# Gate and up projections of a conv-gated feed-forward as Strassen block products, with the down projection as a second phase

## What was changed

The gate (and then the up) projection of two feature tiles is taken as a 2 x 2 product of blocks: output features in two tiles of 128, input features in two halves of 512, and tokens in two sets of 544 (columns 0 to 271 and 544 to 815 in one, the rest in the other). Seven block products in the manner of Strassen stand in for eight. Each is a combination of weight quarters (added by POOL, high part by ACT, low part by POOL, in a ring of seven) times a combination of activation blocks (made once per layer and kept in SBUF), in 24 matmuls of 272 columns; DVE and ACT put the products together. The activation combinations are begun while the memory attention's output projection runs, which now also writes the residual to HBM and scales it in place. Finished hidden tiles are written to HBM as they are made. The down projection starts when all 22 are there, in three parts of 7, 8 and 7 tiles of 8 chunks each, and reads them and the residual back. The loops over chunks are written out. The last two of the six tiles that were prepared ahead for the next layer's input projection are no longer prepared ahead.

```diff
-PART = 6
+HALF = T // 4
+PAIRS = FT
+PARTS = ((0, 7), (7, 8), (15, 7))
...
-    run(g.project, w_o[0], (g.HH, g.HL), 4, 8, To(residual=True, squares=True), then=_gate_and_up(g, io, l, 0, PART), lead=Lead([OUT[:, h, :] for h in range(HEADS)]),
-        loads=_conv_loads(g, io, l), next_lead=_ffn_lead(g))
...
+    def project_out_and_mix():
...
+                for c in range(KT):
...
+                    sp.wait_ge(free.sem, free.at(c + 1))
+                    sp.dma_start(io["yT"][c * P:(c + 1) * P, :], X[:, c, :]).then_inc(moved[c].sem, 16)
...
+                for c in range(KT):
+                    act.wait_ge(free.sem, free.at(c + 1))
+                    if c < KT - 1:
+                        act.activation(g.SQ[1], X[:, c, :], ACT.Square).then_inc(squared.sem, 1)
+                    if c < 4:
+                        act.activation(_mixed(g, 0, 0, c), _halved(X[:, c, :], 0), ACT.Copy, scale=gain(c)).then_inc(lifted.sem, 1)
+                        act.wait_ge(summed.sem, summed.at(c + 1))
+                        act.activation(_mixed(g, 1, 0, c), _mix_sum(g, 1, c), ACT.Copy, scale=gain(c)).then_inc(lifted.sem, 1)
+                    if c == 2:
+                        act.wait_ge(added.sem, added.at(1))
+                        _raise_combo(act, g, 0, 0).then_inc(raised.sem, 1)
+                    if c:
+                        act.wait_ge(moved[c - 1].sem, moved[c - 1].at(16))
+                        act.wait_ge(lowered.sem, lowered.at(2 * min(c, 4)))
+                        act.activation(X[:, c - 1, :], X[:, c - 1, :], ACT.Copy, scale=gain(c - 1)).then_inc(scaled.sem, 1)
+                    if c >= 5:
+                        j = c - 5
+                        for b in (2, 3):
+                            act.wait_ge(summed.sem, summed.at(4 + 2 * j + b - 1))
+                            act.activation(_mixed(g, b, 0, j), _mix_sum(g, b, j), ACT.Copy).then_inc(lifted.sem, 1)
...
+                for c in range(KT):
+                    g.onto_residual(dve, c, c % 2, 0, c < KT - 1)
+                    if c < 4:
+                        lo, total = _mixed(g, 0, 1, c), _mix_sum(g, 1, c)
+                        dve.tensor_tensor(total, _halved(X[:, c, :], 0), _halved(X[:, c, :], 1), ALU.add).then_inc(summed.sem, 1)
+                        dve.wait_ge(lifted.sem, lifted.at(2 * c + 1))
+                        dve.scalar_tensor_tensor(lo, _halved(X[:, c, :], 0), gain(c), _mixed(g, 0, 0, c).bitcast(F32), ALU.mult, ALU.subtract).then_inc(lowered.sem, 1)
+                        dve.wait_ge(lifted.sem, lifted.at(2 * c + 2))
+                        dve.scalar_tensor_tensor(_mixed(g, 1, 1, c), total, gain(c), _mixed(g, 1, 0, c).bitcast(F32), ALU.mult, ALU.subtract).then_inc(lowered.sem, 1)
+                    if c >= 5:
+                        j = c - 5
+                        dve.wait_ge(scaled.sem, scaled.at(c))
+                        _mix_halves(dve, g, 2, j).then_inc(summed.sem, 1)
+                        _mix_halves(dve, g, 3, j).then_inc(summed.sem, 1)
+                        for b in (2, 3):
+                            dve.wait_ge(lifted.sem, lifted.at(8 + 2 * j + b - 1))
+                            _lower_mixed(dve, g, b, j).then_inc(lowered.sem, 1)
...
+def _pair(io, l, p):
+    w = (io["ffn_w_gate"], io["ffn_w_up"])[p % 2][l]
+    return w.rearrange("(k p) n -> p k n", p=P)[:, :, (p // 2) * 2 * P:(p // 2 + 1) * 2 * P]
+COMBOS = ((1, 0, 1, 1, ALU.add), (1, 0, 0, 0, ALU.subtract), (0, 0), (1, 1), (0, 0, 0, 1, ALU.add), (0, 0, 1, 1, ALU.add), (0, 1, 1, 1, ALU.subtract))
+def _quarter(raw, n, k):
+    return raw[:, 4 * k:4 * k + 4, n * P:(n + 1) * P]
+def _combo_source(g, p, m):
+    if len(COMBOS[m]) == 2:
+        return _quarter(g.PAIR_RAW[p % 2], *COMBOS[m])
+    return g.COMBO_SUM[m]
+def _add_combo(nc, g, p, m):
+    raw = g.PAIR_RAW[p % 2]
+    n0, k0, n1, k1, op = COMBOS[m]
+    return nc.gpsimd.tensor_tensor(g.COMBO_SUM[m], _quarter(raw, n0, k0), _quarter(raw, n1, k1), op)
+def _raise_combo(act, g, p, m):
+    return act.activation(g.RING[m][0], _combo_source(g, p, m), ACT.Copy)
+def _lower_combo(nc, g, p, m):
+    return nc.gpsimd.tensor_tensor(g.RING[m][1], _combo_source(g, p, m), g.RING[m][0].bitcast(F32), ALU.subtract)
+def _halved(v, h):
+    return v.rearrange("p (r h i) -> p r h i", h=2, i=HALF)[:, :, h, :]
+def _mixed(g, b, part, j):
+    return g.MIX[b][part][:, j, :].rearrange("p (r i) -> p r i", i=HALF)
+def _mix_sum(g, b, j):
+    return g.MIX_SUM[b][:, j, :].rearrange("p (r i) -> p r i", i=HALF)
+MIXES = {2: (0, 1, 4, 1, ALU.subtract), 3: (4, 0, 0, 0, ALU.subtract), 5: (0, 0, 4, 1, ALU.add), 6: (4, 0, 4, 1, ALU.add)}
+def _mix_halves(dve, g, b, j):
+    k0, h0, k1, h1, op = MIXES[b]
+    return dve.tensor_tensor(_mix_sum(g, b, j), _halved(g.X[:, k0 + j, :], h0), _halved(g.X[:, k1 + j, :], h1), op)
+def _lower_mixed(dve, g, b, j):
+    lo = _mixed(g, b, 1, j)
+    src = _halved(g.X[:, 4 + j, :], 1) if b == 4 else _mix_sum(g, b, j)
+    return dve.tensor_tensor(lo, src, _mixed(g, b, 0, j).bitcast(F32), ALU.subtract)
-                    g.products(pe, (g.HH, g.HL), KT, 2 * tiles, SPANS, None if first else tile_halved, o=o_hidden, summed_within=not first, order=None if first else lead.order)
-                    g.products(pe, (g.HIDH, g.HIDL), tiles, 8, SPANS, tile_made, o=o_down)
...
+                for p in range(2, PAIRS):
+                    sp.wait_ge(made.sem, made.at(7 * (p - 1)))
+                    sp.dma_start(g.PAIR_RAW[p % 2], _pair(io, l, p)).then_inc(pair_in[p % 2].sem, 16)
+                    if p % 2 == 0 and p >= 4:
+                        sp.wait_ge(finished.sem, finished.at(p - 2))
+                        for f in (p - 4, p - 3):
+                            sp.dma_start(hidden[f * P:(f + 1) * P, :], CONV[f % 2]).then_inc(stored_h.sem, 16)
...
+                def add(n):
+                    p, m = n // 7, n % 7
+                    if n >= LAST or len(COMBOS[m]) == 2:
+                        return
+                    if m == 0:
+                        pool.wait_ge(pair_in[p % 2].sem, pair_in[p % 2].at(16 * (p // 2 + 1)))
+                    if p:
+                        pool.wait_ge(whole.sem, whole.at(n - 6))
+                    _add_combo(nc, g, p, m).then_inc(added.sem, 1)
+                add(1)
+                for n in range(1, LAST):
+                    add(n + 1)
+                    pool.wait_ge(raised.sem, raised.at(n + 1))
+                    _lower_combo(nc, g, n // 7, n % 7).then_inc(made.sem, 1)
+                for c in range(DOWN):
+                    pool.wait_ge(w_loaded[c % 2].sem, w_loaded[c % 2].at(16 * (c // 2 + 1)))
+                    if c == 0:
+                        pool.wait_ge(whole.sem, whole.at(LAST - 1))
+                    elif c == 1:
+                        pool.wait_ge(whole.sem, whole.at(LAST))
+                    else:
+                        pool.wait_ge(full.sem, full.at(c - 1))
+                    g.halve(nc.gpsimd, c % 2, down(c)[1])
...
+                def product(n):
+                    p, m = n // 7, n % 7
+                    pe.wait_ge(made.sem, made.at(n + 1))
+                    if n == 3:
+                        pe.wait_ge(rooted.sem, rooted.at(1))
+                    if p == 0 and m >= 2:
+                        pe.wait_ge(lowered.sem, lowered.at((15, 16, 20, 24, 28)[m - 2]))
+                    if n >= 4:
+                        q, k = (n - 4) // 7, (n - 4) % 7
+                        if k < 3:
+                            pe.wait_ge(copied.sem, copied.at(3 * q + k + 1))
+                        else:
+                            pe.wait_ge(drained.sem, drained.at(4 * q + k - 2))
+                    out = bank_pair(n)
+                    (wh, wl), (xh, xl) = g.RING[m], g.MIX[m]
+                    for r in range(2):
+                        a = slice(r * HALF, (r + 1) * HALF)
+                        for k in range(4):
+                            last = g.pass_of(pe, out[:, r, :], (wh[:, k, :], wl[:, k, :]), (xh[:, k, a], xl[:, k, a]), k, 4)
+                    last.then_inc(whole.sem, 1)
+                for n in range(LAST):
+                    product(n)
+                    if n == 1:
+                        sum_squares()
+                for c in range(DOWN):
+                    first, tiles = PARTS[c // 8]
+                    hi, lo = g.slot(g.WHI[c % 2], tiles), g.slot(g.WLO[c % 2], tiles)
+                    pe.wait_ge(w_split.sem, w_split.at(c + 1))
+                    if c < 2:
+                        pe.wait_ge(drained.sem, drained.at(4 * PAIRS - 2 + c))
+                    else:
+                        pe.wait_ge(free.sem, free.at(c - 1))
+                    if c % 8 == 0:
+                        for k in range(tiles):
+                            pe.wait_ge(tile_ready.sem, tile_ready.at(first + k + 1))
+                            xh, xl, _ = tile_of(first + k)
+                            for n, (a, m) in enumerate(SPANS):
```

(190 more changed lines are left out.)

340 lines of the change are left out of this document (239 added, 101 removed).

## What the kernel has to compute

```
def _conv_ffn(h, c0, w_gate, w_up, conv_w, conv_b, w_down):   # h = rms_norm(x) * gain
    L = h.shape[1]
    g = h @ w_gate                       # (tokens, 1024) @ (1024, 2816)
    u = h @ w_up
    gg = jnp.concatenate([c0.astype(g.dtype), g], axis=1)
    c = conv_b + sum(gg[:, j:j + L] * conv_w[j] for j in range(CONV_W))   # CONV_W = 3
    y = (jax.nn.gelu(c, approximate=False) * u).astype(h.dtype) @ w_down
    return y, gg[:, L:]
```

## Baseline

| what | value |
| --- | --- |
| time, median of 3 runs | 3130.72 us (3117.26 to 3131.22) |
| profiled execution, span | 3118.9 us |
| PE busy | 2997.3 us (96%), 18267 matmuls |
| PE weight loads busy | 2869.0 us (92%) |
| DVE busy | 1534.2 us (49%) |
| ACT busy | 529.9 us (17%) |
| POOL busy | 1046.7 us (34%) |
| DMA | 175.97 MB, mean 56 GB/s |

### Its profile

The page is one execution under the profiler, slowest core; times in us unless marked ns, Lnnn a source line. Parts: engine busy times, 40 slices in busy tenths (PEclk is TensorE's granted clock), DMA queues, the critical chain, the costliest instruction groups (busy, mean ns, idle before and its releaser), DMA issues. The chain is left out here.

```text
span 3118.9 us, 43873 instructions
## 1 busy us (share of the span) xinstructions
PE 2997.3 (96%) x18267; PEld 2869.0 (92%) x18267; DVE 1534.2 (49%) x1878; ACT 529.9 (17%) x852; POOL 1046.7 (34%) x524
## 2 busy tenths in 40 slices
PE   7999999899999999999999998999999999999999
PEld 6989898799999999999998995698789999999999
DVE  4165734466436346256254536535456525446253
ACT  3101412630000000002111023702530000000000
POOL 3312432034344344343321232333034344344343
PEclk9989999999999999999998998899999999999999
DMA  3111222411111111112211120031411111111112
GB/s 126 42 42 51 80 61 61 137 52 45 39 49 45 42 47 42 46 41 73 80 34 35 35 83 16 29 97 55 142 51 41 42 47 47 41 47 44 44 44 84
DMA packets 274644, 175.97 MB, mean 56 GB/s; under 512 B 15390, under 2 KB 261534, under 8 KB 274526
## 3 DMA queue, kind: packets, MB, share of 16 engines
q1 hardware_dynamic: 265502, 169.83, 18.0%
q10 hardware_dynamic: 9024, 4.46, 0.5%
HBM read 158.00 MB, written 16.27 MB: 56 GB/s over the span
## 5 line engine op out<-in xcount | busy, mean ns | idle before, releaser
L329 PE MATMUL psum<-moving_hi,w_hi 128*128 128x384 f32 (+1 forms) x3888 | 1290.5, 332 | 45.8 <-DVE moving_lo L346 17.8
L331 PE MATMUL psum<-moving_hi,w_lo 128*128 128x384 f32 (+1 forms) x3888 | 1279.5, 329 | 0.0
L330 PE MATMUL psum<-moving_lo,w_hi 128*128 128x384 f32 (+1 forms) x3888 | 1278.8, 329 | 0.0
L291 POOL TENSOR_TENSOR w_hi<-w_raw,one 128x1024 fp32r<-128x1024 f32 (+2 forms) x236 | 404.4, 1714 | 1869.2 <-PE psum L331 1519.1
L329 PEld LDWEIGHTS psum<-moving_hi,w_hi 128*128 128x128 f32 x3888 | 739.5, 190 | 60.4 <-issue 49.1
L330 PEld LDWEIGHTS psum<-moving_lo,w_hi 128*128 128x128 f32 x3888 | 739.6, 190 | 0.6 <-issue 0.5
L331 PEld LDWEIGHTS psum<-moving_hi,w_lo 128*128 128x128 f32 x3888 | 738.8, 190 | 0.0
L296 POOL TENSOR_TENSOR w_lo<-w_raw,w_hi 128x1024 fp32r<-128x1024 f32 (+2 forms) x236 | 572.9, 2427 | 18.5
L386 DVE TENSOR_TENSOR residual<-psum,residual 128x768 f32 (+1 forms) x192 | 130.0, 719 | 478.6 <-PE psum L331 477.9
L329 PE MATMUL psum<-hidden_hi,w_hi 128*128 128x384 f32 (+1 forms) x1056 | 344.6, 326 | 3.1 <-DVE hidden_lo L2160 3.1
L331 PE MATMUL psum<-hidden_hi,w_lo 128*128 128x384 f32 (+1 forms) x1056 | 345.1, 327 | 0.0
(11 more groups left out here) (362 smaller groups left out, 2690.2 us busy)
## 6 DMA issues: line engine op xcount, KB each, us to landing
w_raw<-in_ffn_w_gate SPq DMA_DIRECT2D x44, 512.0 KB, 3.8
w_raw<-in_ffn_w_up SPq DMA_DIRECT2D x44, 512.0 KB, 3.8
w_raw<-in_ffn_w_down SPq DMA_DIRECT2D x48, 384.0 KB, 3.5
w_raw<-in_od_w_in SPq DMA_DIRECT2D x22, 512.0 KB, 3.8
w_raw<-in_ev_w_in SPq DMA_DIRECT2D x20, 512.0 KB, 3.9
w_raw<-in_mem_w_kv SPq DMA_DIRECT2D x16, 512.0 KB, 3.8
work_h<-in_cache_mem_kT SPq DMA_DIRECT2D x4, 2048.0 KB, 8.6
work_h<-in_cache_mem_v SPq DMA_DIRECT2D x4, 2048.0 KB, 13.2
```

Of the source, the lines that this page charges most:

```text
L291: nc.gpsimd.tensor_tensor(hi, raw, ONE.to_broadcast([P, kt * P]), ALU.mult).then_inc(own.sem, 1)
L329: pe.matmul(out, sh, mh, start=(k == 0), stop=False)
L330: pe.matmul(out, sh, ml, start=False, stop=False)
L331: return pe.matmul(out, sl, mh, start=False, stop=(k == kt - 1))
```

## Forecast, written ahead of the run

The prediction took PE as the only bound in the feed-forward: 118 us saved on gate and up matmuls, less 28 us of added waits and lower clock, gives 90 us gained and 3041 us, range 3010 to 3090.

## Timing with the edit

The kernel now needs 8.0% more time.

The changed kernel takes 3377.83 us (median of 4 runs, 3373.18 to 3378.59) against 3130.88 us (4 runs), a ratio of 1.0799 with a 95% interval of 1.0777 to 1.0821: 247 us slower. A gain of 90 us was forecast.

A forecast was written before the change was run, and what follows sets the result against it.

The forecast's parts named there:

- the matmuls: Gate and up projections: 6336 matmuls become 7392 narrower at 0.125 us each, 1042 us become 924 us, 118 us gained.
- the side work should fit: Gate and up stage: POOL needs 13 us per 21 us of PE, DVE about 33 us of 42.
- the fixed costs: Waits at feed-forward start, in memory output projection, at down projection start, plus lower clock: 14 us a layer, 28 in all.
- The rival of the prediction: DVE and the ring, PSUM and recombination chain set the pace: 24.5 us per group, near 3195 us; slower had chance 0.05.

## Afterwards

### Why the prediction was wrong

**The main cause.** DVE and POOL hold each other up when both work in SBUF, and that, not PE, sets the pace of the gate and up stage. In each group of seven products POOL does twelve instructions and DVE 14 (up) or 34 (gate), many with two operands in SBUF; such a DVE instruction of 64 to 544 columns takes 1.1 to 1.8 us beside POOL instead of 0.2 to 0.8 us. DVE empties the banks of the seventh product 15 us after those of the sixth product are full, PE waits 5.0 us on average (38 waits, 188.6 us in the launch), and its clock falls to half behind such a stop. With POOL's instructions cut to 16 elements, which leaves out most of the weight combinations, and every instruction of DVE, ACT and PE kept, the kernel took 3078.0 us against 3377.8: 300 us, more than the whole slowdown of 247 us.

**Where they collide.** The Trainium skill's page "SBUF — State Buffer", section "Who interferes with whom", says that a DVE instruction with two inputs in SBUF contends with a GpSimd instruction that reads SBUF, and calls the lock on the ports that the two share exclusive. The trace agrees: a DVE multiplication of 544 columns took 1.69 us beside POOL and 0.73 us without, a DVE instruction that takes one input from PSUM 0.71 us in either case, and a 16-element addition on POOL 0.22 us beside a DVE read of PSUM and 1.30 us behind a DVE instruction of 1.29 us. Two operands in SBUF are not needed: with three multiplications made one, a DVE copy of 16 columns took 1.27 us on average, and 0.17 us in the changed kernel, where it mostly ran while POOL stood still.

**Right: the matmuls.** A matmul of 272 columns was put at 0.125 us, from 256 columns at 0.118 us and the mixture of 384 and 320 at 0.1645 us. Measured: 0.125 us, and 800 matmuls per 100 us once nothing stopped PE. Seven narrow products so cost less than eight wide ones, by 59 us a layer.

**The step that failed: "the side work should fit".** It added up busy times and compared 33 us of DVE with 42 us of PE for a gate and an up group.
- The durations were wrong. POOL's instructions were taken as half of those with twice the elements, 0.86 and 1.2 us; they took 1.6 and 1.7 us, and 1.3 us even where DVE did not hold them up. DVE's sums were given at most 1.0 us, half of a 1088-column addition at 1.98 us; they took 1.1 to 1.8 us. That 1.98 us is a mean over unequal durations: in the trace of before the 35 additions took 1.29 us at the least and in the median, and up to 3.10. A 544-column sum takes 0.72 us where POOL does not hold it up. An extra that is paid per instruction does not halve with the width, and the change cuts DVE's and POOL's work into more and smaller instructions. DVE was busy 48 us per pair of groups (84% of 56.6 us, from 593 matmuls in 100 us), not 33; with POOL nearly still it was about 28 us (67% of 42 us).
- A sum of busy times was the wrong test. PSUM banks come free at fixed places in DVE's list, and the seventh product was read behind up to ten other instructions after the sixth. Moving that read ahead of the scaling, with all work kept, gave 102 us; making one multiplication out of three, with all columns kept, gave 104 us. In both, PE's long stops moved to the first read of the next group, and 51 to 52 us per pair of groups remained where PE needs 42.

**What a stop costs beyond itself.** With POOL narrow, the gate and up stage of layer 0 takes 484 us (685.0 to 1169.4) instead of 628 (691.0 to 1319.5). Of the 144 us, 98 are PE's waits for DVE's reads (103.5 against 5.1). Of the other 46, 44 are slower matmuls: about 470 of the stage's 3696 started more than 0.18 us after the one before them, waits not counted, and cost 50 us more than at the full pace, against 60 and 7 us with POOL narrow. After a stop of 3.98 us, for one, fifteen started 0.227 us apart, 1.5 us lost. The mean granted clock of 700 to 1160 us was 0.89 against 0.99. The Trainium skill's page "TensorE: Matmul & The Clock Gate", section "HAM oscillation — how this bites in real kernels", describes a kernel whose waits bring the half clock back again and again; the trace agrees, with 0.50 granted from 970.9 us on after the stop that ended at 970.3 us, and already at 1000.2 us, the end of a stop of 6.90 us.

**Mis-sized: the fixed costs.** They were put at 14 us a layer. Set against the kernel before, the run with narrow POOL instructions shows what they are in layer 0, in us, from the first matmul of the memory output projection to the first of the next layer's input projection:

| stage | before | changed | changed, POOL narrow |
| --- | --- | --- | --- |
| memory output projection, to the first gate matmul | 52.4 | 61.6 | 60.1 |
| gate and up | 793.2 (this and the next two rows) | 628.5 | 484.4 |
| wait before the down projection | | 13.2 | 13.2 |
| down projection | | 265.7 | 265.7 |
| sum | 845.6 | 969.0 | 823.4 |

A new boundary of two program blocks stops PE for 8.6 us where it was 1.9. The gate and up stage took 22 us on top of its 462 us of block products: 10.8 us of waits near its start (3.9 for a combined activation, 1.7 for a weight combination of POOL, 5.1 for a read by DVE), about 7 us of half clock, 4 us of the matmuls that sum squares, which the kernel before has too. The down projection starts 13 us late, because after the last product DVE still has 12 us of sums and scaling to do, beside POOL, before it splits the first hidden tile; 3 to 4 us had been expected. So even without the collision the gain is 22 us a layer and not 45: of the 59 us that the matmuls save, 37 are lost, where 14 had been put. Twice 22 is about the 43 us by which that run beats the kernel before.

**The rival of the prediction was the outcome.** The prediction had named DVE and the chain of recombination as what could set the pace, at 24.5 us per group of seven instead of 21, and gave a slower kernel 5%. The group took 28.3 us (168 matmuls, 593 in 100 us); 44 groups at 7.3 us more than 21 make 321 us on top of the forecast 3041, 3362 us, near the 3378 measured. Why DVE would be slow, the wait for POOL, was not in it.

Open: the collision was not taken away with the whole computation kept, so no run shows such a version faster than the kernel before. With the seventh product read early, and the whole computation kept, the kernel still took 3275.4 us. What decides which DVE instructions meet one of POOL's was not traced either.

### What to carry to other kernels

Before work is moved onto an idle DVE or POOL, look at what the same instruction takes in the trace with the other engine busy and with it idle, and count instructions, not columns: smaller pieces pay about the same wait each (here 1.0 to 1.1 us for 64, 208, 272 or 544 columns). Take the lowest and the median duration, not the mean, before halving one. Then follow the list of the engine that empties PSUM from bank to bank, and ask for each bank how long after its last matmul it comes free. A fast algorithm that saves an eighth of the matmuls saves nothing if its sums run on engines that block each other, and each stop of 4 to 7 us, as here, is paid a second time in TensorE's clock.

### What was unexpected of the hardware

- The wait is per instruction and hits the narrowest worst: a 64-column DVE multiplication took 1.30 us on average in the changed kernel and 0.21 us with POOL narrow, and a copy of 2 columns 0.72 against 0.16 us.
- POOL took 1.3 to 1.8 us for 512 elements depending on what DVE did beside it, so both engines' busy shares (DVE 84%, POOL 66% of 800 to 1200 us) contain time in which they only waited.
- After a stop of 3.98 us PE ran four matmuls in 0.6 us before the granted clock fell to 0.50; after one of 6.90 us it was at 0.50 from the first. With only POOL's additions narrow the stops on the seventh product were 1.5 us at most, and the clock stayed at 1.00 from 800 to 1200 us.
